# New engine orders at the end of the MLP, down products by chunk, and convolution squares moved, in a two-layer encoder

## The diff under test

The lists MLP_ACT and MLP_DVE hold the same steps in another order. In `two_groups`, the second half of the products runs chunk by chunk over the tiles of a bank group, and waits for the first chunk and the second separately. The squares of convolution chunk 2 are taken on ScalarE between the copy of kr and the wait for the rotated kr, and no longer behind the kh copies. The diff, cut to its core (of the two lists, only stretches of VectorE's):

```diff
@@ MLP_DVE: the last big group
-group_hidden.1.7 group_value.3.1 group_sum.1.5 group_part.1 group_part.2 group_part.3 group_part.4 group_hidden.1.4
-group_hidden.1.5 group_part.5 group_part.6 group_sum.1.6 group_value.3.0 group_hidden.1.6 group_part.7
-group_hidden.1.2 group_part.8 group_use.0 group_sum.1.3 group_use.1 group_hidden.1.3 group_part.9 group_part.10
...
+group_hidden.1.7 group_value.3.1 group_sum.1.5 group_part.1 group_hidden.1.4 group_hidden.1.5 group_sum.1.6
+group_value.3.0 group_part.2 group_hidden.1.6 group_part.3 group_part.4 group_part.5 group_part.6 group_hidden.1.2
+group_part.7 group_sum.1.3 group_part.8 group_part.9 group_part.10 group_hidden.1.3 group_part.11 group_use.0
...
@@ MLP_DVE: the last two items
-whole.2 sum_down.0.6 sum_down.0.7 low.98 whole.3 value.30.0 rest.30.0 value.30.1 low.99 add_x.1.0.0 rest.30.1
-add_x.1.0.1 add_x.1.0.2 sum_chunk.1.0.1 value.31.0 low.100 low.101 rest.31.0 chunk.1.0.0 chunk.1.0.1 value.31.1
-chunk.1.0.2 low.102 low.103 rest.31.1 add_x.1.0.3 add_x.1.0.4 add.31.0 sum_chunk.1.0.2 sum_chunk.1.0.3 add.31.1
...
+sum_down.0.6 sum_down.0.7 low.98 value.30.0 whole.3 rest.30.0 value.30.1 low.99 add_x.1.0.0 rest.30.1 add_x.1.0.1
+add_x.1.0.2 value.31.0 sum_chunk.1.0.1 low.100 add_x.1.0.3 rest.31.0 low.101 value.31.1 low.102 low.103 rest.31.1
+add_x.1.0.4 sum_chunk.1.0.2 sum_chunk.1.0.3 add.31.0 sum_chunk.1.0.4 add.31.1 add.31.2 add_x.1.0.5 add_x.1.0.6
...
@@ TensorE
+                def one_tile(bank, slot, m, k):
+
+                    tile = 2 * (m % 4) + k
+                    return split_product(ps[:, bank, :], wh[:, slot, tile, :], wl[:, slot, tile, :],
+                                         gh[:, k, hs(1)], gl[:, k, hs(1)], False, k == 1)
+
                 def two_groups(q, at, bank_free):
...
                         last.then_inc(half_out, 1)
-                        for m in ms:
-                            if m == 0:
-                                pe.wait_ge(up_lo, whole_at(L, q + 1, 1))
-                            if m % 4 == 0:
-                                unit_ready(L, at[1] + m // 4)
-                            two_tiles(4 + m - ms[0], slot_of(at[1] + m // 4), m, gh[:, :, hs(1)], gl[:, :, hs(1)],
-                                      start=False).then_inc(down_out, 1)
+                        for k in range(2):
+                            if ms[0] == 0:
+                                pe.wait_ge(up_lo, whole_at(L, q + 1, k))
+                            for m in ms:
+                                if m % 4 == 0 and k == 0:
+                                    unit_ready(L, at[1] + m // 4)
+                                last = one_tile(4 + m - ms[0], slot_of(at[1] + m // 4), m, k)
+                                if k:
+                                    last.then_inc(down_out, 1)
@@ ScalarE
+            def conv_squares(L, j):
+
+                for t in range(2):
+                    act.wait_ge(cv_done, L * 6 + 2 * j + t + 1)
+                    nc.scalar.activation(cvs[:, t, :], cv[:, hs(t)], ACT.Square).then_inc(cv_sq, 1)
...
                     if kind == "kr":
                         act.wait_ge(in_out, L * 36 + n + 1)
                         copy(sq[NOPE:P, 1, :], ps[0:NOPE, IN_BANK[n], :]).then_inc(kr_copy, 1)
+                        for c in range(CHUNKS - 1):
+                            if MULT_AT[c] + 1 == n:
+                                conv_squares(L, c)
                         act.wait_ge(kr_f, L * 2 + t + 1)
...
                     for j in range(CHUNKS - 1):
                         if MULT_AT[j] + 1 == n:
-                            for t2 in range(2):
-                                act.wait_ge(cv_done, L * 6 + 2 * j + t2 + 1)
-                                nc.scalar.activation(cvs[:, t2, :], cv[:, hs(t2)], ACT.Square).then_inc(cv_sq, 1)
+                            if kind != "kr":
+                                conv_squares(L, j)
```

More of the change, by code:

```diff
@@ L282 @@
 group_unit.3 group_square.1.0 group_hidden.0.2 group_hidden.0.3 group_square.2.1 group_part.0 group_unit.4
[L283 to L300, removed]
+group_square.2.0 group_hidden.1.1 group_hidden.1.7 group_square.3.1 group_part.1 group_part.2 group_hidden.1.4
@@ new lines @@
+group_part.3 group_hidden.1.5 group_part.4 group_part.5 group_part.6 group_hidden.1.6 group_square.3.0 group_part.7
+group_hidden.1.2 group_part.8 group_part.9 group_part.10 group_hidden.1.3 group_part.11 group_part.12 group_part.13
+group_part.14 group_part.15 group_part.16 group_part.17 group_part.18 group_part.19 group_part.20 group_part.21
+square_down.0.0 square_down.0.1 group_part.22 group_part.23 group_part.24 square_down.0.4 square_down.0.5
+group_part.25 group_part.26 group_part.27 group_unit.5 square_down.0.2 square_down.0.3 square_down.0.6 square_down.0.7
@@ new lines @@
+high.98 hidden.30.0 high.99 post.1.0 hidden.30.1 chunk.1.0.0 chunk.1.0.1 high.100 high.101 hidden.31.0 chunk.1.0.2
+chunk.1.0.3 high.102 high.103 hidden.31.1 chunk.1.0.4 chunk.1.0.5 square_down.1.0 high.104 chunk.1.0.6 square_down.1.1
+high.105 chunk.1.0.7 square_down.1.2 embed.0 high.106 embed.1 square_down.1.3 embed.2 high.107 embed.3 square_down.1.4
+square_down.1.5 embed.4 embed.5 square_down.1.6 square_down.1.7 embed.6 embed.7 high.108 embed.8 embed.9 embed.10
+high.109 pre.1.0 embed.11 embed.12 embed.13 embed.14 high.110 embed.15 high.111 post.1.1 chunk.1.1.0 high.112
@@ new lines @@
+chunk.1.1.1 chunk.1.1.2 gate.0 high.113 high.114 use.0 chunk.1.1.3 high.115 chunk.1.1.4 gate.1 chunk.1.1.5 use.1
+gate.2 chunk.1.1.6 use.2 gate.3 chunk.1.1.7 gate.4 use.3 use.4 pre_high.1.1 gate.5 pre.1.1 use.5 gate.6 use.6 gate.7
+use.7 high.116 post.2.0 gate.8 use.8 high.117 chunk.2.0.0 chunk.2.0.1 chunk.2.0.2 gate.9 high.118 chunk.2.0.3 gate.10
+high.119 gate.11 chunk.2.0.4 high.120 gate.12 chunk.2.0.5 high.121 chunk.2.0.6 gate.13 chunk.2.0.7 use.9 use.10
+pre_high.2.0 gate.14 use.11 use.12 high.122 use.13 use.14 gate.15 high.123 use.15 post_high.2.1 high.124 high.125
@@ L301 @@
+pre.2.0 high.126 high.127 post.2.1 chunk.2.1.0 chunk.2.1.1 chunk.2.1.2 chunk.2.1.3 in.5 chunk.2.1.4 chunk.2.1.5
+chunk.2.1.6 chunk.2.1.7 in.7
 """)
@@ L306 @@
 group_hidden.0.3 group_value.2.1 group_part.0 group_value.2.0 group_unit.4 group_hidden.1.1 group_sum.1.7
-group_hidden.1.7 group_value.3.1 group_sum.1.5 group_part.1 group_part.2 group_part.3 group_part.4 group_hidden.1.4
-group_hidden.1.5 group_part.5 group_part.6 group_sum.1.6 group_value.3.0 group_hidden.1.6 group_part.7
-group_hidden.1.2 group_part.8 group_use.0 group_sum.1.3 group_use.1 group_hidden.1.3 group_part.9 group_part.10
-group_part.11 group_use.2 group_part.12 group_use.3 group_part.13 group_use.4 group_use.5 group_use.6 group_part.14
@@ L316 @@
-add_x.1.0.1 add_x.1.0.2 sum_chunk.1.0.1 value.31.0 low.100 low.101 rest.31.0 chunk.1.0.0 chunk.1.0.1 value.31.1
-chunk.1.0.2 low.102 low.103 rest.31.1 add_x.1.0.3 add_x.1.0.4 add.31.0 sum_chunk.1.0.2 sum_chunk.1.0.3 add.31.1
-sum_chunk.1.0.4 add.31.2 add_x.1.0.5 add_x.1.0.6 sum_chunk.1.0.5 add_x.1.0.7 sum_chunk.1.0.6 add.31.3 sum_down.1.1
-add.31.4 low.104 sum_chunk.1.0.7 sum_down.1.2 add.31.5 low.105 add.31.6 add.31.7 sum_down.1.3 chunk.1.0.3 low.106
-chunk.1.0.4 chunk.1.0.5 chunk.1.0.6 chunk.1.0.7 low.107 sum_down.1.4 sum_down.1.5 sum_down.1.6 sum_down.1.7 low.108
@@ L321 @@
[L321 to L330, removed]
@@ L331 @@
-add_x.2.1.1 add_x.2.1.2 chunk.2.1.0 add_x.2.1.3 chunk.2.1.1 add_x.2.1.4 chunk.2.1.2 add_x.2.1.5 sum_chunk.2.1.1
-add_x.2.1.6 sum_chunk.2.1.2 add_x.2.1.7 chunk.2.1.3 sum_chunk.2.1.3 chunk.2.1.4 sum_chunk.2.1.4 in.4 chunk.2.1.5 in.6
-chunk.2.1.6 sum_chunk.2.1.5 sum_chunk.2.1.6 chunk.2.1.7 sum_chunk.2.1.7
+group_hidden.1.7 group_value.3.1 group_sum.1.5 group_part.1 group_hidden.1.4 group_hidden.1.5 group_sum.1.6
+group_value.3.0 group_part.2 group_hidden.1.6 group_part.3 group_part.4 group_part.5 group_part.6 group_hidden.1.2
@@ new lines @@
+group_part.7 group_sum.1.3 group_part.8 group_part.9 group_part.10 group_hidden.1.3 group_part.11 group_use.0
+group_part.12 group_use.1 group_use.2 group_part.13 group_use.3 group_use.4 group_part.14 group_use.5 group_use.6
+group_part.15 group_part.16 group_use.7 group_use.8 group_part.17 group_part.18 group_part.19 group_part.20
+group_use.9 whole.0 sum_down.0.1 group_part.21 group_part.22 group_part.23 group_part.24 group_part.25 group_use.10
+group_part.26 sum_down.0.4 group_use.11 group_part.27 group_use.12 group_use.13 group_use.14 group_unit.5 group_use.15
@@ new lines @@
+group_use.16 group_use.17 group_use.18 group_use.19 sum_down.0.5 whole.1 sum_down.0.2 sum_down.0.3 whole.2
+sum_down.0.6 sum_down.0.7 low.98 value.30.0 whole.3 rest.30.0 value.30.1 low.99 add_x.1.0.0 rest.30.1 add_x.1.0.1
+add_x.1.0.2 value.31.0 sum_chunk.1.0.1 low.100 add_x.1.0.3 rest.31.0 low.101 value.31.1 low.102 low.103 rest.31.1
+add_x.1.0.4 sum_chunk.1.0.2 sum_chunk.1.0.3 add.31.0 sum_chunk.1.0.4 add.31.1 add.31.2 add_x.1.0.5 add_x.1.0.6
```

(16 more changed lines are left out.)

## The computation

```python
z = rms_norm(x, g_pre_mix) @ w_in                 # q_a | kv_a | k_rope | B | C | conv_in
attn = latent_attention(...)                      # 8 heads, dense softmax
conv = gate_b * short_conv(gate_c * conv_in, w_conv)
mix = concat([group_rms_norm(attn, 8 groups), group_rms_norm(conv, 8 groups)])
x = x + rms_norm(mix @ w_out, g_post_mix)
hm = rms_norm(x, g_pre_mlp)
f = square(relu(hm @ w_mlp_up)) @ w_mlp_down      # 1024 -> 4096 -> 1024
x = x + rms_norm(f, g_post_mlp)
gate = sigmoid(rms_norm(x, g_pre_ple) @ w_ple_gate)
x = x + rms_norm(gate * (p @ w_ple_proj), g_post_ple)
```

## The kernel as it stood

| | before |
|---|---|
| median of 3 runs | 2738.32 us (2738.3 to 2738.32) |
| profiled execution, own time | 2738.88 us |
| its span in the trace | 2737.0 us |
| TensorE busy | 2689.4 us (98%) |
| VectorE busy | 2046.3 us (75%) |
| ScalarE busy | 1394.5 us (51%) |
| GpSimd busy | 302.2 us (11%) |
| granted TensorE clock, mean | 0.996 |

### Profiler output for the unedited kernel

How to read it: one execution, slowest core, us unless ns; L and a number is a source line. 1 busy time by engine, 2 the same in 40 slices (tenths; PEclk the granted TensorE clock), 3 DMA queues, 4 the chain that set the end, 5 groups by cost and what they waited for, 6 DMA issues and landing times.

```text
span 2737.0 us, 34593 instructions
## 1 busy us (share of the span) xinstructions
PE 2689.4 (98%) x12816; PEld 2237.7 (82%) x12816; DVE 2046.3 (75%) x2763; ACT 1394.5 (51%) x2395; POOL 302.2 (11%) x329
## 2 busy tenths in 40 slices
PE   8999999999999999999999999999999999999997
PEld 7878888888888888878888788888888888887785
DVE  5468888476777777798866688883867777778986
ACT  4337888564333333346644378884633333333563
POOL 0230000001111111110013200000011111111000
PEclk9999999999999999999999999999999999999998
DMA  4211112531111111133232111133311111111322
GB/s 164 78 59 49 34 34 67 188 108 70 62 54 49 40 59 47 62 116 108 93 121 71 58 41 34 29 133 128 139 47 47 62 54 52 40 56 54 139 93 77
DMA packets 85942, 206.18 MB, mean 75 GB/s; under 512 B 8976, under 2 KB 37776, under 8 KB 84752
## 3 DMA queue, kind: packets, MB, share of 16 engines
q1 hardware_dynamic: 85776, 203.97, 22.0%
HBM read 172.42 MB, written 31.52 MB: 75 GB/s over the span
## 4 chain that ended last, share of the span: by engine, by line
PE 90%; DVE 7%; ACT 1%; issue 1%; DMA 0%; POOL 0%; SPq 0%; DVEq 0%; ACTq 0%
PE ps L1118 27%; PE ps L1120 26%; PE ps L1119 26%; PE ps L1324 4%; PE ps L1349 2%; PE ps L1348 2%; DVE wl L2091 2%; DVE xf L2515 1%; DVE nm L2327 1%; PE ps L1157 0%; PE ps L1158 0%; DVE ptl L2334 0%; PE ps L1289 0%; DVE xf L2145 0%; DVE xf L2148 0%
## 5 line engine op out<-in xcount | busy, mean ns | idle before, releaser
L1118 PE MATMUL ps<-hh,wh 128*128 128x512 f32 x2160 | 849.6, 393 | 8.3 <-DVE hl L2127 8.3
L1119 PE MATMUL ps<-hl,wh 128*128 128x512 f32 x2160 | 842.1, 390 | 0.0
L1120 PE MATMUL ps<-hh,wl 128*128 128x512 f32 x2160 | 841.8, 390 | 0.0
L1608 ACT ACTIVATE wh<-raw 128x256 fp32r<-128x256 f32 (+2 forms) x510 | 318.5, 631 | 420.3 <-PE ps L1120 292.5
L2091 DVE TENSOR_TENSOR wl<-raw,wh 128x256 fp32r<-128x256 f32 (+2 forms) x510 | 381.6, 760 | 159.8 <-ACT wh L1608 159.4
L1118 PEld LDWEIGHTS ps<-hh,wh 128*128 128x128 f32 x2160 | 406.4, 188 | 95.8 <-DVE wl L2091 8.3
L1119 PEld LDWEIGHTS ps<-hl,wh 128*128 128x128 f32 x2160 | 406.4, 188 | 87.4 <-issue 3.9
L1120 PEld LDWEIGHTS ps<-hh,wl 128*128 128x128 f32 x2160 | 406.3, 188 | 84.8
L2515 DVE TENSOR_TENSOR xf<-xf,ps 128x1024 f32<-128x1024 f32 x280 | 337.8, 1215 | 37.7 <-PE ps L1120 36.3
L1118 PE MATMUL ps<-hx,wh 128*128 128x512 f32 x448 | 174.8, 390 | 4.1 <-DVE hy L2091 4.1
L1119 PE MATMUL ps<-hx,wh 128*128 128x512 f32 x448 | 174.3, 389 | 0.0
(11 more groups left out here) (234 smaller groups left out, 4287.6 us busy)
## 6 DMA issues: line engine op xcount, KB each, us to landing
raw<-w_units SPq DMA_DIRECT2D x170, 512.0 KB, 3.4
raw<-w_units SPq DMA_DIRECT2D x112, 256.0 KB, 3.0
x_mid<-xf SPq DMA_DIRECT2D x4, 2048.0 KB, 8.0
xf<-x_mid SPq DMA_DIRECT2D x4, 2048.0 KB, 7.9
hh<-mix_hi SPq DMA_DIRECT2D x14, 512.0 KB, 6.3
hl<-mix_lo SPq DMA_DIRECT2D x14, 512.0 KB, 7.4
stage<-w_head SPq DMA_DIRECT2D x16, 320.0 KB, 3.3
mix_hi<-cyh SPq DMA_DIRECT2D x8, 512.0 KB, 2.6
```

What stands on the lines that cost most here:

```text
L1118: nc.tensor.matmul(dst, ah, bh, start=start, stop=False)
L1119: nc.tensor.matmul(dst, ah, bl, start=False, stop=False)
L1120: return nc.tensor.matmul(dst, al, bh, start=False, stop=stop)
L1608: return nc.scalar.activation(dst, src, ACT.Copy, **more)
```

## Forecast, written ahead of the run

TensorE was taken to bound the kernel, busy 2689.4 of 2737.0 us. The terms 5.2 + 4.5 + 2.5 - 1.2 of new waits gave 11 us, so 2738.3 becomes 2727.3 us, within 2722.5 to 2733.5.

## Timing with the edit

The edit saved 0.75% of the run time.

| | before | after |
|---|---|---|
| median | 2738.32 us (4 runs) | 2719.09 us (4 runs, 2718.12 to 2719.49) |
| ratio | | 0.9925, 95% interval 0.9912 to 0.9938 |
| profiled execution: span | 2737.0 us | 2717.6 us |
| TensorE busy | 2689.4 us (98%) | 2684.6 us (99%) |
| VectorE busy | 2046.3 us | 2039.7 us |

The kernel is 19.2 us faster, where 11 were forecast. The work is the same, 34593 instructions in both; the time came out of TensorE's waits and of the slower matmuls behind some of them.

A forecast was written before the change was run, and what follows sets the result against it.

The forecast's parts named there:

- That the change is worth the waits of TensorE that it removes: Whole kernel: gain equals TensorE waits removed less those made; 11 us in sum, 2738.3 becoming 2727.3 us.
- Squares: Convolution's squares, both layers: taken ahead of the kr wait, ending before TensorE comes; about 5.2 us of 6.2 gained.
- a loss where attention starts: Start of attention, after the convolution's squares: some of the squares' gain given back, leaving about 5.2 us in all.
- Last down products: Last down products, both layers: chunk 0 products run first, VectorE makes both gl a little earlier; 4.5 of 5.1 us back.
- Last big group: Last big group: value.3.0 ahead of four parts brings hy sooner, though TensorE may wait for later parts; 2.5 of 4.1 us.
- New waits: Waits of TensorE the change makes: 1.2 us taken off; bank-freeing adds at the last down products may cost 0.5 a layer.

## Review

### Why the prediction was right in direction and wrong in size

The kernel got faster by 19.2 us (2738.32 to 2719.09), outside the range of 2722.5 to 2733.5 and nearly twice the 11 us forecast. The main cause is that TensorE, which bounds the kernel, lost 15.4 us to waits for the convolution's squares, for gl (a low part that VectorE makes) at the last down products and for hy (a sum of hidden values) at the last big group, and that all but 0.2 us of these went. With them went 4.8 us of TensorE's busy time, part of which was matmuls at a lower clock behind the waits. The squares moved alone gave 7.9 us (4.4 to 10.7 by the interval), and the new orders of ScalarE and VectorE alone 10.5 us (6.3 to 13.7).

- **That the change is worth the waits of TensorE that it removes** was right for the larger part. The three lines of 6.2, 5.1 and 4.1 us fell to 0, 0 and 0.2, and the new waits came to 0.5 us: 14.7 of the 19.4 us by which the span fell. The step that failed is that TensorE's busy time was taken as given: it fell from 2689.4 to 2684.6 us.
- **The clock behind the waits was left out of the sum.** This is the largest term missed. A wait was priced at its own length. In the trace of the kernel before, TensorE stood idle 2.6 us for gl in the first layer, and behind it eight matmuls of 128x512 start 0.40 to 0.43 us apart instead of 0.23; the granted clock is 0.50 there, its lower level of 1.2 GHz, and 0.62 in the mean over 4.5 us, which loses (1 - 0.62) x 4.5 = 1.7 us. The same mean stands behind the second layer's wait for the squares; in the kernel after, neither is there. With matmuls that nobody reads put into the waits for gl and for the squares, so that TensorE was not idle for most of them, the kernel took 2734.56 us instead of 2738.80, 4.2 us less (the interval of the ratio, 0.9976 to 0.9994, makes it 1.6 to 6.6 us). In its trace, 1.3 and 1.6 us of that stand at the two places where the clock had fallen, and none behind the other two waits, where it had not. By the median the 4.2 us are half of the 8.2 us by which the forecast was short. The Trainium skill (TensorE: Matmul & The Clock Gate, "What's actually happening") has a gate in front of the array's clock that passes half of the pulses when the array has been idle. The spacing of up to 0.43 us against 0.23 and the granted 0.50 agree with that half.
- **Squares: 5.2 us forecast.** The mechanism was right: ScalarE takes the squares before it waits for kr, they are finished 0.7 us before TensorE comes, and the whole wait of 6.2 us went. The forecast took off 1 us for a loss where attention starts. There was none: with this part alone, the first layer from the hundredth matmul (past the slow ones of the start) to attention took 188.66 us instead of 191.97, and the second layer's stretch with the squares 324.15 instead of 329.16. That is 3.3 and 5.0 us for a wait of 3.1 us in each; behind the second one the clock had fallen.
- **Last down products: 4.5 us forecast, from the products by chunk.** The wait did go, but the reason was wrong. The chunk order alone gave nothing (2738.64 us against 2739.02): the wait for gl left, and waits of 1.8 us for the weights' low parts and 2.2 us for the bank-freeing adds came in its place. The step that failed is that the second gl was taken for the limit. What the runs show instead is that VectorE was late with other work for TensorE as well, in a stretch where it was busy 11.69 of 12 us. Taking three low parts out from between the two gl gave nothing either (2739.04 us against 2738.80): the wait for gl fell from 5.1 to 1.9 us and one of 4.0 us came for the adds. Of the orders tried, only the whole new one helps, in which all of these steps come earlier. Counted from TensorE's first product on the last items, the second gl is finished at +4.78 us instead of +6.74, and the add of tile 3 starts at +15.93 instead of +18.83. With the orders alone the wait for gl was 1.2 us, and the first layer's last items took 22.44 us instead of 26.03; the chunks on top of that order are worth the 0.43 us a layer from there to 22.01.
- **Last big group: 2.5 us forecast of 4.1.** Nearly all of it went, and the parts that now come later made no wait. The hidden tile value.3.0, from which hy is made, stood behind six parts and other steps until 1165.88, while TensorE was at the group's products from 1161.48 on; in the new order one part stands before it (five are moved behind it, where the forecast counted four), and it is taken at 1158.07, with the products beginning at 1156.98. The two stretches before the last items fell by 2.5 and 1.8 us.
- **New waits: 1.2 us forecast**, 0.5 us came.

Added up: 4.2 us of clock, 1.0 + 0.6 + 1.4 us by which the three waits were marked down too far, and 0.7 us of new waits that did not come make 7.9 of the 8.2 us. The clock's term is known only to 1.6 to 6.6 us, so that the sum comes out so near is in part luck.

What stays open: which steps of the new orders bring the gain, and whether ScalarE's list matters beside VectorE's; no run parted them. The rows show two sources for the second gl, which is finished 2.0 us earlier by TensorE's time. The last step that both orders have in the same place, a low part of weights, starts 14.99 us before TensorE's first product on the last items, against 14.18 in the kernel before, so 0.8 us come from the order further up. The remaining 1.2 us come from the order within. There VectorE no longer stands idle for 1.22 us until ScalarE has squared the first value, since another step of 1.22 us now fills that gap; three low parts, some 2 us, have also left the stretch, and an addition of two steps, 1.4 us, has come into it.

### What to carry to other kernels

Where TensorE bounds a kernel and waits for a few microseconds, look at the spacing of the matmuls behind the wait as well as at its length, and price both. Before taking one step out of the way of a named wait, look whether the engine that it waits for is idle at all in that stretch: with VectorE busy 11.7 of 12 us, two changes that removed all or most of the named wait brought new ones of about the same size. Look further up in its queue, too: the order that did take time off also filled an idle gap of 1.22 us that lay ahead of the busy stretch.

### What the runs showed of the hardware

The clock does not fall behind every wait of the same length. In the kernel before, the wait of 2.6 us for gl was followed by a spacing of 0.43 us in the first layer, and by nearly full rate in the second (24.69 us for the last items, against 26.03). With the squares moved alone, the clock fell behind it in both (25.99 and 25.90 us). A wait of 2.0 us was followed by a granted clock of 0.62 over 4.5 us, in the run with three low parts moved. So the cost of one wait differs by 1.3 us between executions and kernels that are otherwise alike, and the parts of a change don't add up to better than that.

Taking some of the waits away did not take the clock's cost away in these traces. Between the start and the last matmuls, the granted clock falls to 0.50 twice in the kernel before, and twice in each of the kernels with the squares, the chunks, the orders or the three low parts changed alone, each time behind one or another of the waits of 2 us and more that are left. In the kernel after and in the one with matmuls in the waits it stays at 1.00. The times also vary more where such waits are left: the kernel before took 2737.37 to 2742.25 us in its 22 runs beside the first experiments, the one with the waits filled 2734.12 to 2736.05, the one after 2718.12 to 2719.49.

VectorE's low parts are slower while GpSimd works. Here are the timelines of VectorE and GpSimd at the last big group of the kernel before:

```profile
1155.13 0.69 DVE L2091 TENSOR_TENSOR hx<-stage,hx 128x512 fp32r<-128x512 f32 x1 [0.70 <-ACT hx L1608]
...
1160.64 1.80 POOL L2648 TENSOR_TENSOR raw<-raw,spare 128x256 f32<-128x256 f32 x2
1161.77 1.23 DVE L2091 TENSOR_TENSOR hx<-tmp,hx 128x512 fp32r<-128x512 f32 x1
1162.40 1.19 POOL L2652 TENSOR_TENSOR raw<-raw 128x256 f32<-128x256 f32 x1
1162.91 1.23 DVE L2091 TENSOR_TENSOR hy<-stage,hy 128x512 fp32r<-128x512 f32 x1
...
1165.88 0.68 DVE L2474 SCALAR_TENSOR_TENSOR xacc<-ps,rpre 128x512 f32<-128x512 f32 x1
```

The same subtraction takes 0.69 us with GpSimd idle and 1.23 us with GpSimd at work beside it. In the kernel after, an instruction that reads one input from PSUM and one from SBUF runs beside GpSimd:

```profile
1156.41 2.34 POOL L2664 TENSOR_TENSOR raw<-raw,spare 128x256 f32<-128x256 f32 x2
```

```profile
1158.07 0.68 DVE L2490 SCALAR_TENSOR_TENSOR xacc<-ps,rpre 128x512 f32<-128x512 f32 x1
```

It takes the same 0.68 us as the row at 1165.88 above, with GpSimd idle. The Trainium skill (SBUF — State Buffer, "Who interferes with whom") says that a VectorE instruction with two inputs in SBUF contends with a GpSimd instruction that reads SBUF, and that one with at most one such input, outside the two-port modes, does not. The traces agree with both halves. How much of the wait for hy came from this and how much from the order is not shown, since no run took GpSimd's work away.
